# Keys stored unscaled with their root inside the sigmoid, x transposed on chip for the first tiles, and a second store buffer in the pooling mixer

**Trace summary.** The page is one execution under the profiler, slowest core; times in us unless marked ns, Lnnn a source line. Parts: engine busy times, 40 slices in busy tenths (PEclk is TensorE's granted clock), DMA queues, the critical chain, the costliest instruction groups (busy, mean ns, idle before and its releaser), DMA issues.

```text
span 1779.3 us, 40516 instructions; the slowest of 8 cores (1764.9 to 1779.3 us)
## 1 busy us (share of the span) xinstructions
PE 1549.5 (87%) x14344; PEld 843.7 (47%) x14344; DVE 1185.0 (67%) x1949; ACT 1019.0 (57%) x1447; POOL 355.9 (20%) x526
## 2 busy tenths in 40 slices
PE   2798889998899898988869878799999999999996
PEld 0443444443343343434324334466666666666663
DVE  1357888889999989999978868434434443443443
ACT  1366677877878877878768868233333233323331
POOL 2111222331332323333231221210100000010000
PEclk9899999999999989999989989699999999999998
DMA  9773423455253325232364344452222222222220
GB/s 204 204 150 76 94 58 75 99 85 87 74 81 68 86 38 87 45 56 39 70 99 103 76 129 146 115 147 68 79 70 76 98 80 70 68 80 69 80 73 36
DMA packets 94467, 157.40 MB, mean 88 GB/s; under 512 B 22528, under 2 KB 64064, under 8 KB 92224
## 3 DMA queue, kind: packets, MB, share of 16 engines
q1 hardware_dynamic: 72624, 109.71, 20.1%
q0 software_dynamic: 21648, 45.10, 16.9%
HBM read 187.26 MB, written 29.39 MB: 122 GB/s over the span
## 4 chain that ended last, share of the span: by engine, by line
PE 60%; DVE 10%; ACT 9%; issue 9%; POOL 4%; DMA 4%; SPq 3%; DVEq 0%; ACTq 0%; POOLq 0%
PE BG L1247 10%; PE Z L1261 10%; PE PX L1220 6%; PE Z L1155 6%; PE BG L1006 5%; PE BG L1019 4%; ACT FT L1436 4%; PE PX L1285 3%; PE PX L976 3%; DVE MS L1633 2%; DVE XT L1669 2%; PE PX L1179 2%; ACT FT L1470 2%; DMA yscr<-XT 2%; PE PX L1185 2%
## 5 line engine op out<-in xcount | busy, mean ns | idle before, releaser
L1436 ACT ACTIVATE FT<-Z 128x1024 f16<-128x1024 f32 x576 | 569.3, 1028 | 148.6 <-PE PX L1220 81.1
L1491 ACT ACTIVATE MS<-BG 128x512 f32<-128x512 f32 x128 | 76.4, 597 | 337.0 <-PE BG L1247 336.8
L1220 PE MATMUL PX<-FT,BIG 128*64 128x256 f16 x2304 | 245.2, 297 | 17.5 <-DVE FT L1648 7.1
L1247 PEld LDWEIGHTS BG<-MS,BIG 128*128 128x128 bf16 x4096 | 241.9, 98 | 31.2 <-issue 1.5
L1247 PE MATMUL BG<-MS,BIG 128*128 128x128 bf16 x4096 | 252.0, 220 | 1.1 <-DVE MS L1573 1.1
L891 POOL COPY MS<-MS 128x4 f16<-128x4 f16 x112 | 128.2, 1145 | 569.1 <-DVE MS L1633 569.0
L1155 PE MATMUL Z<-MS,BIG 64*128 64x256 bf16 x2304 | 214.5, 282 | 25.3 <-ACT FT L1436 24.5
L1633 DVE TENSOR_TENSOR_SCAN MS<-PX,MS 128x520 f16<-128x520 f16 x144 | 177.8, 1234 | 66.4 <-PE PX L1179 64.4
L1706 DVE TENSOR_TENSOR FT<-MS 128x512 bf16<-128x512 f32 x64 | 44.3, 692 | 217.8 <-ACT MS L1491 217.8
L1220 PEld LDWEIGHTS PX<-FT,BIG 128*64 128x64 f16 x2304 | 111.9, 112 | 150.1 <-issue 129.2
L1155 PEld LDWEIGHTS Z<-MS,BIG 64*128 64x128 bf16 x2304 | 77.4, 95 | 159.1 <-issue 151.3
(11 more groups left out here) (161 smaller groups left out, 2207.1 us busy)
## 6 DMA issues: line engine op xcount, KB each, us to landing
BIG<-xkp SPq DMA_DIRECT2D x64, 512.0 KB, 4.6
FT<-g_post SPq DMA_DIRECT2D x47, 512.0 KB, 3.9
XT<-xtp POOLq DMA_DIRECT2D x20, 512.0 KB, 7.7
wuscr<-w_up POOLq DMA_DIRECT2D x32, 256.0 KB, 4.9
wdscr<-w_down POOLq DMA_DIRECT2D x32, 256.0 KB, 4.1
BIG<-wuscr SPq DMA_DIRECT2D x2, 4096.0 KB, 17.1
BIG<-wdscr SPq DMA_DIRECT2D x2, 4096.0 KB, 19.4
BIG<-w_in SPq DMA_DIRECT2D x24, 256.0 KB, 11.6
```

Of the source, the lines that this page charges most:

```text
L1220: inst = e0.matmul(OB[lo:hi, :], lhsT=FVP[pr][:, at + lo:at + hi], rhs=F[k % 3][:, slot, hh * 256:(hh + 1) * 256], start=(t == 0 and part ...
L1247: inst = e0.matmul(BG[r % 2][:, i * 128:(i + 1) * 128], lhsT=WUP[:, kc, (4 * q + i) * 128:(4 * q + i + 1) * 128], rhs=hnT[b % 2][:, kc, :] ...
L1436: e0.activation(out=F[k % 3][:, 1 + 2 * a:3 + 2 * a, :].rearrange("p j (h t) -> p j h t", h=2), in_=Z[n % 2][:, :].rearrange("p (h j t) -> ...
```

**Timings so far.**

- time, median of 3: 1778.63 us (1775.03 to 1929.93)
- profiled execution, own time: 1780.79 us
- its span, slowest core: 1779.3 us (fastest core 1764.9)
- granted TensorE clock, mean, slowest core: 0.955
- PE matmul busy: 1549.5 us (87%)
- VectorE (DVE) busy: 1185.0 us (67%)
- ScalarE (ACT) busy: 1019.0 us (57%)
- GpSimd (POOL) busy: 355.9 us (20%)
- chain that ended last, by engine: PE 60%, DVE 10%, ACT 9%, issue 9%, POOL 4%, DMA 4%, SyncE queue 3%

**Task.**

```python
hn = rms_norm(x, g_mix_pre)
u, q, k, v = split(hn @ w_in)                    # 512 channels each; 8 heads of 64
# stick-breaking attention, strictly causal
z    = einsum('bqhd,bkhd->bhqk', q, k) * 64 ** -0.5
fail = where(mask, log_sigmoid(-z), 0.0)
a    = where(mask, exp(log_sigmoid(z) + cumsum(fail, reverse) - fail), 0.0)
y_sb = rms_norm(a @ v) * g_sb
y_pool = pool_mixer(u, w_pool, pool_scale)       # trailing means over 2/4/8/16 tokens
h = x + rms_norm(concat[y_pool, y_sb] @ w_out, g_mix_post)
h = h + rms_norm(square(relu(rms_norm(h) @ w_up)) @ w_down)
h = h + sigmoid(h @ w_gate) * rms_norm(p @ w_ple)
```

**Patch.** There are four parts.

- Keys: ScalarE copies a projected key tile out of PSUM without a root (VectorE multiplied it by the roots before). The queries now carry the factor -0.125, and the root of the key's token is the per-partition scale of the sigmoid. A score tile of 128x1024 holds two key tiles with different roots, so its one sigmoid becomes two of 128x512. The added mask is now +1e30.
- Start: the first eight tiles of xkp (1,024 tokens) are cast to bf16, transposed by TensorE into the Z banks and copied out, even tiles by VectorE and odd ones by ScalarE. The first four loads of xtp are gone. The list of items at the start is written out anew, and the loads of the weights and of xkp are ordered to fit it.
- Pooling mixer: `yp` is copied into one of two new buffers and stored from there. `mixd` and `yp` shared one buffer before, and both waited for its store.
- The order of the items of a step is slightly different, and the differences of the values (`fv`) are held back by two flushes, not one.

```diff
 EPS = 1e-6
-NEG = -30000.0
+NEG = 1e30
 NM = 16
...
     if kind == "k_mm":
-        last = item[2] == 3 and item[1] > 0
+        last = item[2] == 3 and item[1] > 1
         return [("k_mm_out",) + item[1:3]] + ([("xt_free", item[1])] if last else [])
     if kind == "q":
-        return [("q_out", item[1])] + ([("xt_free", 0)] if item[1] == 0 else [])
+        return [("q_out", item[1])] + ([("xt_free", item[1])] if item[1] < 2 else [])
     if kind == "u":
...
-FLUSHES = {"fv": 1}
+FLUSHES = {"fv": 2}
...
 def start_plan(plan):
-    plan.items += [("w_in", k) for k in range(8)] + [("x_sq", 0), ("x_sq", 1), ("root", 0)]
-    side = {("v_mm", 0, 1, 3): [("x_sq", 2), ("x_sq", 3), ("root", 1)],
-            ("v_mm", 1, 1, 3): [("w_in", k) for k in range(8, 16)],
-            ("k_mm", 0, 2, 3): [("x_sq", 4), ("x_sq", 5), ("root", 2), ("x_sq", 6), ("x_sq", 7), ("root", 3)],
-            ("k_mm", 0, 3, 3): [("w_in", k) for k in range(16, 24)],
-            ("k_mm", 1, 0, 3): [("x_sq", 8), ("x_sq", 9), ("root", 4)],
-            ("k_mm", 1, 2, 3): [("x_sq", 10), ("x_sq", 11), ("root", 5)]}
-    for fill in projections(7):
-        for item, _ in fill:
+    def tile(n):
+        plan.items.extend([("x_cast", n), ("x_sq", n), ("x_tr", n), ("x_ev", n)] + [("root", n // 2)] * (n % 2))
+    def weights(k):
+        plan.items.extend([("w_in", i) for i in range(8 * k, 8 * k + 8)])
+    def fills(*names):
+        for name in names:
+            for part in range(4):
+                plan.add(name + (part,))
+    def single(*items):
+        for item in items:
             plan.add(item)
-            if item in side:
-                plan.flush()
-                plan.items += side[item]
+    tile(0)
+    weights(0)
+    tile(1)
+    fills(("v_mm", 0, 0))
+    tile(2)
+    fills(("v_mm", 0, 1))
+    tile(3)
+    fills(("v_mm", 1, 0), ("v_mm", 1, 1))
     plan.flush()
-ROUND = [("sig", 2, 0), ("val", -1, 3), ("loc", 1, 0), ("xc", 0, 0), ("xt", 0, 0), ("gap", 0, 0), ("loc", 1, 1),
-         ("loc", 1, 2), ("score", 2, 1), ("score", 2, 2), ("gap", 0, 1), ("loc", 1, 3), ("val", 0, 0), ("e", 0, 0),
-         ("loc", 1, 4), ("sig", 2, 1), ("sig", 2, 2), ("gap", 0, 2), ("score", 2, 3), ("tt", 1, 0), ("sig", 2, 3),
-         ("e", 0, 1), ("val", 0, 1), ("score", 3, 0), ("e", 0, 2), ("e", 0, 3), ("scan", 1, 0), ("val", 0, 2),
+    weights(1)
+    fills(("k_mm", 0, 0), ("k_mm", 0, 1))
+    tile(4)
+    fills(("k_mm", 0, 2))
+    tile(5)
+    fills(("k_mm", 0, 3), ("v_mm", 2, 0))
+    tile(6)
+    fills(("v_mm", 2, 1))
+    tile(7)
+    fills(("v_mm", 3, 0), ("v_mm", 3, 1))
+    single(("rbc", 0))
+    fills(("k_mm", 1, 0), ("k_mm", 1, 1))
+    plan.flush()
+    weights(2)
+    fills(("k_mm", 1, 2), ("k_mm", 1, 3), ("q", 0))
+    single(("rbc", 1))
+    fills(("q", 1))
+    plan.flush()
+    plan.items += [("x_sq", 8), ("x_sq", 9), ("root", 4), ("x_sq", 10), ("x_sq", 11), ("root", 5)]
+    single(("v0", 7), ("vlast", 7), ("xf", 7))
+    plan.flush()
+ROUND = [("sig", 2, 0), ("val", -1, 3), ("loc", 1, 0), ("xc", 0, 0), ("xt", 0, 0), ("loc", 1, 1), ("gap", 0, 0),
+         ("score", 2, 1), ("score", 2, 2), ("gap", 0, 1), ("loc", 1, 2), ("loc", 1, 3), ("e", 0, 0), ("val", 0, 0),
+         ("sig", 2, 1), ("sig", 2, 2), ("gap", 0, 2), ("loc", 1, 4), ("score", 2, 3), ("tt", 1, 0), ("e", 0, 1),
+         ("val", 0, 1), ("score", 3, 0), ("e", 0, 2), ("sig", 2, 3), ("e", 0, 3), ("scan", 1, 0), ("val", 0, 2),
          ("gap", 0, 3)]
...
             (0, 0): [("first_tr",), ("first_ev",)]}
+SHARE = (0.25, 0.5, 0.75, 1.0)
...
             self.begin(self.s - 1)
-        at = kk + (j + 1) / 4
+        at = kk + SHARE[j]
         late = 4 if self.s == 0 else 0
...
+        XB = [FT[:, k * 1024:(k + 1) * 1024].bitcast(BF16) for k in range(4)]
+        XJ = [FT[:, 4096 + k * 2048:6144 + k * 2048].bitcast(F32) for k in range(2)]
+        ZX = [Z[k // 2][:, k % 2 * 512:k % 2 * 512 + 512].bitcast(BF16) for k in range(4)]
+        def xt_own(n):
+            return xt_half(n // 2)[:, :, :, n % 2:256:2]
         WINU = WIN[:, 0:4096].rearrange("p (a c) -> p a c", a=8)
...
         Y1 = XT[:, 2560:3072]
+        Y2 = [MS[:, 6936 + 512 * k:7448 + 512 * k] for k in range(2)]
         uH = [XT[:, 3072:3584].bitcast(F16), MS[:, 3072:3584].bitcast(F16)]
...
         d_wout = sem("d_wout")
-        d_yp = sem("d_yp")
+        d_yp = [sem("d_yp0"), sem("d_yp1")]
         d_ys = [sem("d_ys0"), sem("d_ys1")]
...
-            if c == 0:
-                wait_fill(e, "q", 0)
+            if c < 2:
+                wait_fill(e, "q", c)
             else:
...
-            return sum(1 for i in range(h + 1) if xt_slot(i) == xt_slot(h))
+            return sum(1 for i in range(4, h + 1) if xt_slot(i) == xt_slot(h))
+        def wait_cast(e, n):
+            e.wait_ge(s_xcv if n % 2 == 0 else s_xca, n // 2 + 1)
...
                     wait_squares(e, n - 4)
+                    wait_cast(e, min(n - 4, 6 + n % 2))
                 e0.dma_start(out=xs[n % 4], in_=xkp[(8 * s + j) * 128:(8 * s + j + 1) * 128, :].rearrange(
...
                     wait_fill(e, "u", 0)
-                e.wait_ge(d_yp, 16 * 16)
+                for k in range(2):
+                    e.wait_ge(d_yp[k], 16 * 8)
                 e.wait_ge(d_ys[0], 16 * 28)
...
+            load_xs(0)
             for k in range(8):
                 load_w_in(k)
-            for n in range(4):
+            for n in range(1, 4):
                 load_xs(n)
-            for k in range(8, 24):
+            for k in range(8, 16):
+                load_w_in(k)
+            for n in range(4, 8):
+                load_xs(n)
+            for k in range(16, 24):
                 load_w_in(k)
...
                 if kind == "x_sq":
-                    if item[1] + 4 < 64:
+                    if 8 <= item[1] + 4 < 64:
                         load_xs(item[1] + 4)
...
                     wait_out(e, "yp", m)
-                    e0.dma_start(out=yscr[m][:, 0:512], in_=Y1).then_inc(d_yp, 16)
+                    e0.dma_start(out=yscr[m][:, 0:512], in_=Y2[m % 2]).then_inc(d_yp[m % 2], 16)
                 elif kind == "y_store":
...
-            load_xt(0)
             e0.dma_start(out=CST[:, :], in_=consts).then_inc(d_cst, 16)
             e0.dma_start(out=CSF, in_=steps).then_inc(d_csf, 16)
-            load_xt(1)
             e0.dma_start(out=MK, in_=masks.rearrange("p (j t) -> p j t", j=8)).then_inc(d_msk, 16)
...
                 e0.dma_start(out=MS[32 * hh:32 * hh + 32, 8960:9856], in_=maskmm[:, 128:1024]).then_inc(d_mmk, 16)
-            load_xt(2)
-            load_xt(3)
             e0.memset(HALF, -0.5).then_inc(s_const, 1)
...
                     if part == 0:
-                        e.wait_ge(d_xt[xt_slot(h)], 16 * xt_use(h))
+                        if h < 4:
+                            e.wait_ge(s_xev[par], h + 1)
+                        else:
+                            e.wait_ge(d_xt[xt_slot(h)], 16 * xt_use(h))
                         e.wait_ge(out_sem, before)
...
                     inst.then_inc(s_z, 1)
+                elif kind == "x_tr":
+                    n = item[1]
+                    wait_cast(e, n)
+                    if n >= 4:
+                        e.wait_ge(s_xev[n % 2], n // 2 - 1)
+                    for kc in range(8):
+                        inst = e0.transpose(ZX[n % 4][:, kc * 128:(kc + 1) * 128], XB[n % 4][:, kc * 128:(kc + 1) * 128],
+                                            ident)
+                    inst.then_inc(s_xtr, 1)
                 elif kind == "first_wout":
...
                         e.wait_ge(s_rt, h - 3)
-                    e0.activation(out=xs[n % 4], in_=xs[n % 4], func=AF.Square,
+                    e0.activation(out=XJ[0] if n < 8 else xs[n % 4], in_=xs[n % 4], func=AF.Square,
                                   accum_out=SSQ[h % 4][:, par:par + 1]).then_inc(s_xqa, 1)
+                elif kind == "x_cast" and item[1] % 2 == 1:
+                    n = item[1]
+                    e.wait_ge(d_xs[n % 4], 16 * (n // 4 + 1))
+                    if n >= 4:
+                        e.wait_ge(s_xtr, n - 3)
+                    e0.activation(out=XB[n % 4], in_=xs[n % 4], func=AF.Copy).then_inc(s_xca, 1)
+                elif kind == "x_ev" and item[1] % 2 == 1:
+                    n = item[1]
+                    e.wait_ge(s_xtr, n + 1)
+                    e0.activation(out=xt_own(n), in_=ZX[n % 4].rearrange("p (r a t) -> p r a t", r=4, a=2),
+                                  func=AF.Copy).then_inc(s_xev[1], 1)
                 elif kind == "w_u":
...
                     if c > 0:
-                        for pr in range(4):
-                            wait_out(e, "k_mm", c - 1, pr)
                         wait_out(e, "q", c - 1)
...
                                   in_=bank[:, :].rearrange("p (h two t) -> p h two t", h=2, two=2),
-                                  func=AF.Copy).then_inc(out_sem, 1)
```

(58 more changed lines are left out.)

**Predicted.** The prediction saw VectorE as fullest in mid-attention, PE and ScalarE close, with load and store waits at the start and mixer. Its terms, 5 - 12 - 20 = -27 us, gave 1752 us, 8 times in 10 between 1715 and 1788 us.

**After the run.** The edit cost 0.64% of the run time.

The kernel after takes 1787.9 us (median of 4 runs, 1786.34 to 1789.01). Its ratio to the kernel before is 1.0064, with a 95% interval of 1.0048 to 1.0080. It is slower by 0.6%, about 11 us, and the interval does not hold 1. The forecast was 1752 us, 27 us faster, so it had the sign wrong. From here on the time of a kernel is the median of its runs in which no die ran at a lowered clock.

A forecast was written before the change was run, and what follows sets the result against it.

The forecast's parts named there:

- 5 us lost by the part on the keys: Attention: key copies moved to ScalarE and sigmoids split in two; a small net loss of 5 us.
- 12 gained at the start: Start: four loads of 512 KB removed and a better order, casts and transposes fitting into idle engines; -12 us.
- 20 gained by the pooling mixer's second store buffer: Pooling mixer: three stores of the shared buffer leave the chain of waits; -20 us.
- the relief of VectorE and the longer sigmoids cancel nearly: Attention: 44 us of key copies leave VectorE, longer sigmoids add 100 us to ScalarE; net loss 5 us.
- 601 ns for a half: Attention's sigmoids: each 128x512 activation priced at 601 ns, two replacing one sigmoid of 1028 ns.
- the forecast's 0.174: Attention's score tiles: two sigmoids cost about 174 ns more ScalarE time per tile than one.
- The limit passes from one engine at 96% to two at 92%: Mid-attention, 600 to 800 us: VectorE falls from 191.93 to about 184 us, ScalarE rises from 158 to about 185.
- the forecast's own 100 us: Attention: ScalarE time added by the split sigmoids, 0.7 us a step and 100 us over 576 tiles.
- 10 us for four removed loads of 512 KB: Start: the loads leave a stretch with DMA engines busy 0.97 of the time at 203 GB/s; 10 us, all counted.
- two thirds of the 31 us: Pooling mixer: three stores total 31 us on the chain; two thirds counted, as attention steps still need PE and VectorE time.
- strongest way to the other side: Attention: ScalarE's order limits each step, half its 138 us of new work comes through; 1818 us; slower by over 2%: 0.08.

**Why the prediction was wrong.**

It forecast 1752 us and the kernel took 1787.9. Its sum had three terms: 5 us lost by the part on the keys, 12 gained at the start, 20 gained by the pooling mixer's second store buffer. The first failed and made the change slower, the second gave a quarter of what was counted, and the third was too large.

**The main cause is ScalarE's sigmoid, and in it the column of scales.** The forecast said that the relief of VectorE and the longer sigmoids cancel nearly, at 5 us of loss over attention. Against the same kernel with that part undone attention lost 23 us (14.5 up to its last stage and 8.7 in the last). With one whole sigmoid for each tile and a constant scale (the keys' root left out), and everything else as in the kernel after, the kernel took 1744.6 us: the new sigmoids cost 43 us. With two halves and a constant scale it took 1753.4 us. So 34.5 us of the 43 come from reading the root as a column of scales, and 8.8 us from the second instruction. The gain on the other side was there too: moving the key copies from VectorE to ScalarE shortened attention without its last stage by 12 to 17 us, both kernels with whole sigmoids. It is 17 over all of those steps (783.4 us with VectorE's copies against 766.2 with ScalarE's) and 12 without the first twelve, where the two also differ in their start.

The step failed in its price. The forecast took 601 ns for a half, from the copy of a 128x512 block that has no column. The trace of the kernel before also had the right row, the copy of the values: 128x512 f16 out of f32 in PSUM, scaled by a column of roots, 691 ns:

```profile
L1334 ACT ACTIVATE BIG<-BG,ST 128x512 f16<-128x512 f32 x35 | 24.2, 691 | 8.8 <-PE BG L1006 7.4 <-PE BG L1118 1.4
```

The half took 715 ns. As neighbours overlap, the sum for a pair is smaller than 2 x 715: over the execution ScalarE's sigmoid line went from 569.3 to 707.5 us, which is 0.24 us a tile over 576 tiles and not the forecast's 0.174.

The Trainium skill gives the price of both kinds in "ScalarE: Activation LUTs", section "What ACT_TABLE_LOAD costs": an ACTIVATE with immediate scale and bias takes 186 ns plus 0.833 ns for each column, and each [128,1] operand adds about 93 ns. The traces agree: 715 ns with the column and 618 ns without it is a difference of 97 ns. For 1024 columns an estimate from the same figures is 1039 ns, and the whole sigmoid took 1028 to 1030.

It failed in the coupling as well. "The limit passes from one engine at 96% to two at 92%" came out in number, in part by luck: between 600 and 800 us ScalarE was busy for 186.71 us and VectorE for 182.51 us, but with each tile's sigmoids longer than priced. What the forecast missed is that in this loop engines at 92% still wait for each other: between 200 and 1000 us the score matmuls waited 46.0 us for a sigmoid, 27.6 with constant halves, and 20.8 in the kernel before. Of 88.9 us of ScalarE time that the column added, 34.5 reached the end, or 39%; of the 31.9 us for the second instruction 8.8, or 28%. Taken at 39%, the forecast's own 100 us would have been 39 us of loss against the measured relief of 12 to 17 us.

**The start, forecast at -12 us, gave 3.** The forecast worked out 10 us for four removed loads of 512 KB and counted all of it, and 2 more for the better order. Up to 75 us the gain was there: the fills of the start were done 15 us sooner than before (75 against 90 us). Then it was given back. The list put the squares of tiles 8 to 11 of x behind all of those fills, so their four staging buffers came free late, and the next tiles' loads were issued together with the next loads of transposed x. ScalarE then waited 8.4 and 3.6 us for two of those tiles. With the squares moved ahead VectorE's first scan, which marks the end of the start, came 4.5 us sooner (108.5 against 113.0 us, average of the cores) and the kernel took 1785.0 us; that its time fell is not shown, as the intervals of the two ratios overlap. In the kernel with the keys part undone, where the queries' projection also stood ahead of that of the second keys, the first scan came at 102.6 us. That is 13.6 us ahead of the kernel before, close to the 12 of the forecast. In that kernel the key copies were VectorE's as well, and the reordering alone was not tried, so how the other 6 us divide between the two stays open; the kernels with cheaper sigmoids and the fills in the order of the kernel after had their first scan at 112.3 and 113.2 us.

**The mixer, forecast at -20 us, was right in its mechanism and too large.** It took two thirds of the 31 us that three stores of the shared buffer stood on the chain of waits. No store is left among the long pieces of that chain. Putting the shared buffer back made the kernel 12.7 us slower (1800.6 us), of which 9.2 lie in the last attention stage. With whole sigmoids and VectorE's key copies that stage took 14.4 us less than in the kernel before (210.9 against 225.3 us). In the kernel after, 5.7 us are seen, as the new sigmoids take the rest: the stage is 219.6 us with them and 210.5 with whole ones.

Without the part on the keys the forecast sum would have been -32 us. The kernel with that part undone took 1753.0 us, 24 us less than the kernel before beside it. What the prediction named as its strongest way to the other side, ScalarE limiting each step, is near to what happened, at a smaller size than the 1818 us that it gave, and by the sigmoids alone: the key copies on ScalarE did not cost time.

**What to carry to other kernels.**

Price an instruction by the row that has its operands, not only its shape: here a column of scales made a 128x512 activation 97 ns longer, and 1152 of them cost 34.5 us, more than the 23 us that the change gained with constant halves. If an engine goes from four fifths to over nine tenths busy in a loop of engines that wait for each other, count a part of the added time as lost, even where no engine is full; in this kernel it was 28% and 39%. And when a start gets shorter, look at what the next loads wait for: buffers that are freed by work placed at the end of the start give the gain back.

**What the runs showed of the hardware.**

- A copy or sigmoid of 128x512 on ScalarE takes about 0.1 us more with a column of scales: 715 and 717 ns against 622 and 623 ns in the kernel after, 618 ns for the same sigmoid with a constant.
- Splitting a sigmoid in two is cheap by itself: from whole sigmoids to constant halves ScalarE's busy time rose by only 31.9 us for 576 added instructions (1088.9 against 1057.0 us), or 55 ns each.
- The granted clock does not carry most of the loss. Averaged over the eight cores it was 0.954 of 2.4 GHz in the kernel after and 0.963 with the whole sigmoid, between the two levels of 1.2 and 2.4 GHz. By stretches of 200 us from 200 us on it was 0.990, 0.976, 0.916 and 0.894 in the kernel after, and 1.000, 0.974, 0.911 and 0.941 with the whole sigmoid. So it differs by at most 0.01 up to 800 us, and by then the kernel after had lost more than half of the time that the sigmoids cost in attention: against the whole sigmoid it lost 20 us from step 12 to step 84 (at 735 us), and 37 to the last step. How much of the rest goes through the lower clock behind 800 us was not separated.
